# Sums of squares taken over by GpSimd: two feed-forward norms and the gate norm of the first layer

## The chip, the core and the metric

One core of one Trainium2 chip runs one program. The metric is the device time of one execution in microseconds (us); less is better. In what follows PE is TensorE, PEld its weight loads, DVE is VectorE, ACT is ScalarE, POOL is GpSimd, and SP the engine whose queue issues most of the transfers. L984 is line 984 of the kernel before.

## The reference, cut to what matters

Three transformer blocks run one after the other on 256 tokens of 1024 features in float32. The change lies in the first of them, which has two layers. Layer 0 mixes with a state-space part (16 heads, two groups of 512 features) whose output is normed by group, and both layers end with a feed-forward part and a layer norm over the sum:

```python
def layer_norm(x, g, b):
    mu = mean(x); xc = x - mu
    var = mean(xc * xc)
    return xc * rsqrt(var + LN_EPS) * g + b

# layer 0, state-space mixer
y = y * silu(z)
yg = y.reshape(bsz, seqlen, SSD_GROUPS, SSD_INNER // SSD_GROUPS)
yg = yg * rsqrt(mean(yg * yg, axis=-1) + RMS_EPS)

# both layers
x = layer_norm(ALPHA * x + mix, ln_mix_g[i], ln_mix_b[i])
x = layer_norm(ALPHA * x + (silu(x @ w_gate) * (x @ w_up)) @ w_down, ln_ffn_g[i], ln_ffn_b[i])
```

Behind this block come a block with a recurrence, an attention and 32 experts, and a third block with two attentions.

## The kernel before, in words

Features lie on the 128 partitions, so 1024 features are 8 tiles of 128 x 256 (tile, token). A mean over features is a product with a 128 x 128 matrix of ones ("ones", in the tensor `mat`): TensorE adds over the partitions of one tile, and over tiles by accumulating in PSUM. Each float32 product shows as two MATMUL instructions in the trace.

The whole first block is one call of `linear`. SP streams weight panels of 1 MB through a ring of six slots; a panel is requested when the one six places before it has been used. TensorE takes the panels in the order of a list. Beside it ACT and DVE empty the PSUM banks, and generators ("woven" programs) put the other work of each engine between those, each step at a numbered slot; every engine runs its own instructions strictly in the order in which they were written.

**The gate norm of layer 0** (`ssd_layer`). For each of 16 heads POOL makes two products (L1124 of 256 columns, L1126 of 128), which TensorE uses in L936 to L940. ACT squares the eight gated tiles (L1012), each into a tile of `sq` (memory of `first_arena`). TensorE then adds the squares in eight products with ones, four to a group (L984), in the middle of the projection's products (L473). The scaled tiles are needed in the second half of the output projection.

**The feed-forward norms** (`LayerNorm`, those with `split`). The down projection is done with seven half-size products to a panel (`SevenProducts`), three panels to a pair of output tiles. For each panel POOL makes four sums of weights (L631 to L636), TensorE runs the seven products (L433), ACT copies one of them (L652), and DVE combines them: L658, L659, L661, then L664, which raises the signal `combined`; a "keep" (L1183, or L1176 twice at the last panel) adds the result to x. Panel n+1 may open its second PSUM bank only after panel n has been combined.

While the three panels of the last pair run, DVE already centers the first six tiles (L1267) and the last two (L1269), ACT squares the six (L1226), and DVE adds the six squares into one tile with one reduction:

```python
        if self.split:
            self.wait(dve, "squared", 2)
            dve.tensor_reduce(run.shift[:, :], run.sq[:, 0:6, :].rearrange("p t n -> p n t"), AX,
                              ALU.add).then_inc(*self.inc("squares_added_up"))
```

TensorE multiplies this sum with ones (L1196) between the products for the mean (L1199), then the squares of the last two tiles (L1203). The scale is worked out and applied by DVE and ACT, while TensorE runs five panels of another weight matrix (L1364) and then begins the gate projection (L448).

Of the kernel before, what the change touches and what calls it, by code (L numbers as in the profile page):

```python
# [10 lines left out]
ALU = mybir.AluOpType  # L11
ACT = mybir.ActivationFunctionType
AX = mybir.AxisListType.X

P = 128
TOK = 256
# [16 lines left out]
SSD_GROUPS, HPG = 2, 8  # L33
# [121 lines left out]
class Core:  # L155
# [62 lines left out]
    def link(self, which, eng):  # L218

        sig = self.chain[which]  # L220

        def link(ins):
            sig.base += 1
            ins.then_inc(sig.sem, 1)
            eng.wait_ge(sig.sem, sig.base)
        return link
# [556 lines left out]
def ssd_layer(core, run, s):  # L783
    nc, ps = core.nc, core.ps
# [13 lines left out]
    xd, sq, rstd = xbc, z, seg  # L798
# [4 lines left out]
    dtw_loaded, vec_loaded, mat_loaded = core.sem_g, core.sem_h, core.const_loaded  # L803
    x_parts = [core.counter(f"x_part{n}") for n in range(START_PARTS)]
    dt_summed, cond_cleared = core.shared[26:28]

    Z0, C0, H0, B0 = XBC_T, XBC_T + DT, XBC_T + 2 * DT, XBC_T + 3 * DT
    FIRST = 19
# [103 lines left out]
    def tensor(pe):  # L912
        def turn_x(c):
            for t in range(DT):
                mm = pe.transpose(ps[:, 6 + t // 4, (t % 4) * P:(t % 4) * P + P], xbc[:, t, c * P:c * P + P], ident)
            mm.then_inc(x_turned.sem, 1)

        def spread(h):
            if h >= 2:

                pe.wait_ge(seg_ready.sem, seg_ready.at(h - 1))
                pe.wait_ge(exp_ready.sem, exp_ready.at(h - 1))
            if h == 0:
                pe.wait_ge(acs_split.sem, acs_split.at(1))
            pe.matmul(ps[:, 4 + h % 2, 0:TOK], bcast(part_of[:, h:h + 1], [3 * 32, P]), parts[:, :], start=True,
                      stop=True).then_inc(bc_ready.sem, 1)

        def weigh(j):

            pe.wait_ge(w_ready.sem, w_ready.at(2 * j + 2))  # L930
            if j >= 2:

                pe.wait_ge(y_taken.sem, y_taken.at(j - 1))
            pair = [(2 * j + e, ps[HD * e:HD * e + HD, 6 + j % 2, :], wl[:, e, :]) for e in range(2)]
            for h, out, w in pair:
                pe.matmul(out[:, 0:P], xdt[:, 0, h, :], w[:, 0:P], start=True, stop=True)  # L936
            for h, out, w in pair:
                pe.matmul(out[:, P:TOK], xdt[:, 1, h, :], w[:, P:TOK], start=True, stop=False)
            for h, out, w in pair:
                pe.matmul(out[:, P:TOK], hst[:, h // HPG, (h % HPG) * HD:(h % HPG) * HD + HD], w[:, TOK:TOK + P],  # L940
                          start=False, stop=True).then_inc(y_ready.sem, 1)
        for _ in range(14):
            yield
        pe.wait_ge(silu_done.sem, silu_done.at(3))
        pe.wait_ge(decay_done.sem, decay_done.at(1))
        pe.wait_ge(dte_ready.sem, dte_ready.at(1))
        for n, src in enumerate([dt[:, 0:P], dt[:, P:2 * P], acs[:, 0:P], acs[:, P:2 * P], dte[:, :]]):
            pe.transpose(ps[:, 4, 16 * n:16 * n + 16], src, ident[0:16, 0:16])
        for g in range(SSD_GROUPS):
            pe.transpose(ps[:, 4, (g + 1) * P:(g + 2) * P], xbc[:, 8 + g, 0:P], ident)  # L950
        for g in range(SSD_GROUPS):
            for c in range(NB):
                n = g * NB + c
                mm = pe.matmul(ps[:, 5, n * P:n * P + P], xbc[:, 8 + g, c * P:c * P + P],
                               xbc[:, 10 + g, c * P:c * P + P], start=True, stop=True)
        mm.then_inc(small_turned.sem, 1)
        turn_x(0)
        yield
        yield
        pe.wait_ge(x_taken.sem, x_taken.at(1))  # L960
        turn_x(1)
        yield
        yield
        pe.wait_ge(btok_ready.sem, btok_ready.at(1))
        pe.wait_ge(xde_ready.sem, xde_ready.at(1))
        pe.wait_ge(x_taken.sem, x_taken.at(2))
        for g in range(SSD_GROUPS):
            mm = pe.matmul(ps[:, 6 + g, :], btok[:, g, :], xde[:, g * HPG:g * HPG + HPG, :], start=True, stop=True)
        mm.then_inc(state_summed.sem, 1)
        yield  # L970
        pe.wait_ge(cbm_ready.sem, cbm_ready.at(1))
        pe.wait_ge(state_ready.sem, state_ready.at(1))
        for h in range(SSD_HEADS + 2):
            if h >= 3 and h % 2 == 1:
                weigh((h - 3) // 2)
            if h < SSD_HEADS:
                spread(h)
            yield
        yield
        yield  # L980
        pe.wait_ge(squared.sem, squared.at(DT))
        for g in range(SSD_GROUPS):
            for k in range(4):
                mm = pe.matmul(ps[:, 4 + g, 0:TOK], core.m("ones"), sq[:, 4 * g + k, :], start=(k == 0), stop=(k == 3))  # L984
        mm.then_inc(squares_summed.sem, 1)

    def scalar(act):
        for _ in range(6):
# [44 lines left out]
    def vector(dve):  # L1033
# [74 lines left out]
        for t in range(DT):  # L1108
# [3 lines left out]
            if t == 3:  # L1112
                yield

    def gpsimd(pool):
        pool.wait_ge(cbm_ready.sem, cbm_ready.at(1))
        pool.wait_ge(silu_done.sem, silu_done.at(3))
        for h in range(SSD_HEADS):
            g = h // HPG
            pool.wait_ge(exp_ready.sem, exp_ready.at(h + 1))  # L1120
            if h >= 2:

                pool.wait_ge(y_ready.sem, y_ready.at(h - 1))
            pool.tensor_tensor(wl[:, h % 2, 0:TOK], ex[:, h % 2, 0:TOK],  # L1124
                               cbm[:, g * NB:g * NB + NB, :].rearrange("p a b -> p (a b)"), ALU.mult)
            pool.tensor_tensor(wl[:, h % 2, TOK:TOK + P], ex[:, h % 2, TOK:TOK + P],  # L1126
                               xbc[:, 10 + g, P:TOK], ALU.mult).then_inc(w_ready.sem, 1)
        yield

    def xd_ready(pe, k):  # L1130
# [2 lines left out]
    def close():  # L1133
        for part in x_parts:
            part.close(16)
        for sig, n in ((acs_split, 1), (dtw_loaded, 16), (vec_loaded, 16), (mat_loaded, 16), (core.sem_e, 1)):
            sig.close(n)
        for sig, n in zip(core.shared, (1, 1, 1, XBC_T, 3, 1, 1, NB, NB, 1, 1, 1, 1, 1, *(SSD_HEADS,) * 5, DT, DT, DT, 1, 1, 1, DT, 1, 1)):
            sig.close(n)
    programs = ((step_sums, stepped(tensor)), (steps, conditions, stepped(scalar)), (stepped(vector),), (stepped(gpsimd),),  # L1140
# [4 lines left out]
class LayerNorm:  # L1145
# [39 lines left out]
    def tensor(self, pe):  # L1185
        core, ps, x, sq, ones = self.core, self.core.ps, self.core.x, self.run.sq, self.core.m("ones")
# [4 lines left out]
        if self.split:  # L1191
            self.wait(pe, "centered", 2)
            for t in range(4, 8):
                if t == 6:
                    self.wait(pe, "squares_added_up", 1)
                    pe.matmul(ps[:, 5, 0:TOK], ones, self.run.shift[:, :], start=True, stop=False)  # L1196
                if t >= 6:
                    core.wait_tile(pe, self.first + t)
                mm = pe.matmul(ps[:, 4, TOK:], ones, x[:, t, :], start=(t == 4), stop=(t == 7))  # L1199
            mm.then_inc(*self.inc("mean"))  # L1200
            for t in (6, 7):
                self.wait(pe, "squared", t - 3)
                mm = pe.matmul(ps[:, 5, 0:TOK], ones, sq[:, t, :], start=False, stop=(t == 7))  # L1203
            mm.then_inc(*self.inc("power"))
            self.fill(pe, 5)
            return
# [40 lines left out]
    def vector(self, dve):  # L1247
        core, ps, x, run, rstd = self.core, self.core.ps, self.core.x, self.run, self.core.rstd
        link = core.link("dve", dve)
# [17 lines left out]
            dve.tensor_tensor(part, part, across(run.shift, 3), ALU.add).then_inc(*self.inc("centered"))  # L1267
        late = x[:, 6:8, :]
        link(dve.scalar_tensor_tensor(out=late, in0=late, scalar=self.alpha, in1=across(run.shift, 2), op0=ALU.mult, op1=ALU.add))  # L1269
        if self.split:  # L1270
            self.wait(dve, "squared", 2)
            dve.tensor_reduce(run.shift[:, :], run.sq[:, 0:6, :].rearrange("p t n -> p n t"), AX,
                              ALU.add).then_inc(*self.inc("squares_added_up"))
        yield self.first + 6
        if not self.split:
            self.add_last(dve)
# [16 lines left out]
        for k in range(DT):  # L1293
            if k == 4:
                move(4)
            self.wait(dve, "moved", 1 + k // 4)
            dve.scalar_tensor_tensor(out=x[:, k, :], in0=x[:, k, :], scalar=self.g(k), in1=rstd[:, :], op0=ALU.mult,
                                     op1=ALU.mult).then_inc(*self.inc("scaled"))


class LeadingNorm:
# [440 lines left out]
def first_block(core, bias):  # L1742
    nc = core.nc
    with ExitStack() as s:
        run = FirstRun(core, s)
# [91 lines left out]
        def turn_h(name, first):  # L1837
            def program(dve):
                for k0 in range(0, FF_T, KG):
# [14 lines left out]
               weave=Weave((*pe_ssd, *(n.tensor for n in norms), window.tensor, modulation_rest, *(f[0] for f in finishes), leading.tensor),  # L1854
                           (*act_ssd, embedding_loads, *(n.scalar for n in norms), parts_of_bias.scalar, window.scalar, leading.scalar),
                           (*dve_ssd, *(n.vector for n in norms), *turns, parts_of_bias.vector, window.vector, *(f[1] for f in finishes), leading.vector),
                           pool_ssd))
        ssd_close()
        parts_of_bias.close()
        leading.close()  # L1860
# [904 lines left out]
class UnscaledStart:  # L2765
# [36 lines left out]
    def gpsimd(self, pool):  # L2802
        pool.tensor_copy(self.xg[:, :, TOK], self.core.mod3[:, 0:8]).then_inc(*self.inc("columns"))  # L2803
# [1380 lines left out]
```

## Time and profile before

| what | value |
|---|---|
| median of 3 runs | 2286.16 us (2285.6 to 2288.53) |
| the profiled execution | 2286.71 us; its span, first to last instruction, 2285.1 us |
| TensorE busy | 2192.2 us, 96% of the span |
| DVE / ACT / POOL busy | 926.3 / 383.5 / 459.1 us |
| granted TensorE clock, mean | 0.996 |

The profile follows one execution. The 1.6 us between its time and its span lie outside of the recorded instructions. Times in rows are counted from the span's start. A start and a duration stand ahead of each merged group; the end of a matmul is modelled, so spacing is read from the starts.

### The profile page before, as it was taken

The page shows a single profiled execution, that of the slowest core. Times are in us where ns is not written, and L with a number is a line of the kernel's source. Part 1 is how long each engine was busy: PE and PEld are TensorE (multiplying, and loading weights), DVE is VectorE, ACT ScalarE, POOL GpSimd, SP SyncE. Part 2 cuts the span into 40 slices and gives each one's busy share as a digit, 9 for nine tenths or more (in the row PEclk, how much of TensorE's full clock was granted, in tenths as well). Part 3 has the DMA queues.
Part 4 walks back from the last instruction along what each step waited for, and adds up shares of the span by engine and source line. Part 5 has one row for each costly group of instructions (what it writes and reads, how often), then busy time and mean ns, then how long its engine had stood idle before and what let it go on. Part 6 is the DMA issues. An engine that isn't in the chain of part 4 may idle for free. (4 is left out here: it accounts for less than half of the span.)

```text
span 2285.1 us, 35177 instructions
## 1 busy us (share of the span) xinstructions
PE 2192.2 (96%) x14539; PEld 1496.6 (65%) x14539; DVE 926.3 (41%) x1975; ACT 383.5 (17%) x864; POOL 459.1 (20%) x416
## 2 busy tenths in 40 slices
PE   8999999999999998998999999999999999989999
PEld 7888899986799987887633333333333333348887
DVE  4242465645444564626333333222333322245332
ACT  2210221124111023225200000000000000022331
POOL 0120598820088851022000000000000000001200
PEclk9999999999999999999999999999999999999999
DMA  7434744465754454323699999999999999982522
GB/s 267 144 129 147 242 166 158 172 225 199 313 207 167 165 182 161 130 112 117 257 421 427 427 428 429 427 427 428 402 429 428 428 428 428 427 342 102 179 71 102
DMA packets 62307, 619.23 MB, mean 271 GB/s; under 512 B 6928, under 2 KB 8208, under 8 KB 13712
## 3 DMA queue, kind: packets, MB, share of 16 engines
q1 hardware_dynamic: 60336, 612.13, 67.4%
q10 hardware_dynamic: 1856, 5.45, 0.7%
q8 instruction: 87, 1.43, 0.2%
q14 instruction: 28, 0.23, 0.0%
HBM read 616.50 MB, written 1.05 MB: 270 GB/s over the span
## 5 line engine op out<-in xcount | busy, mean ns | idle before, releaser
L2986 PE MATMUL ps<-expert_ring,moe_xg 128*64 128x512 f32 x1280 | 281.8, 593 | 9.8 <-DMA expert_ring<-we_dram 9.6
L3032 PE MATMUL ps<-expert_ring,mix_y 128*64 128x512 f32 x1024 | 228.6, 596 | 11.8 <-DMA expert_ring<-we_dram 11.8
L2986 PEld LDWEIGHTS ps<-expert_ring,moe_xg 128*64 128x64 f32 x1280 | 90.5, 137 | 189.8 <-issue 167.2
L473 PE MATMUL ps<-x_res,ring 128*128 128x256 f32 x896 | 200.4, 382 | 6.5 <-DMA x_res<-x_dram 6.5
L3298 DVE TENSOR_SCALAR mix_y<-ps 128x512 f32<-128x512 f32 x32 | 22.1, 692 | 421.5 <-PE ps L2986 421.5
L473 PEld LDWEIGHTS ps<-x_res,ring 128*128 128x128 f32 x896 | 168.9, 191 | 32.3 <-DMA ring<-w_in_dram 5.9
L2803 POOL COPY unscaled_x<-modulations 128x8 f32<-128x8 f32 x1 | 0.2, 198 | 935.3 <-POOLq L3087 935.3
L2986 PE MATMUL ps<-ring,moe_xg 128*64 128x512 f32 x768 | 168.2, 593 | 0.5 <-DVE moe_xg L2947 0.3
L3032 PEld LDWEIGHTS ps<-expert_ring,mix_y 128*64 128x64 f32 x1024 | 69.8, 137 | 148.4 <-issue 126.6
L631 POOL TENSOR_TENSOR seven_weights<-ring 128x512 f32<-128x512 f32 (+1 forms) x72 | 94.1, 1307 | 323.8 <-DVE seven_x_turned L647 287.0
L3200 ACT ACTIVATE mix_y<-mix_y 128x512 f32<-128x512 f32 x32 | 20.1, 630 | 740.6 <-DVE mix_y L3298 740.6
L473 PE MATMUL ps<-third_h,ring 128*128 128x256 f32 x576 | 128.3, 380 | 0.0
L2986 PEld LDWEIGHTS ps<-ring,moe_xg 128*64 128x64 f32 x768 | 54.6, 137 | 105.3 <-issue 99.0
L473 PEld LDWEIGHTS ps<-third_h,ring 128*128 128x128 f32 x576 | 108.5, 190 | 15.8 <-issue 1.5
L632 POOL TENSOR_TENSOR ring<-ring 128x512 f32<-128x512 f32 (+1 forms) x72 | 105.2, 1462 | 0.0
L433 PE MATMUL ps<-x_res,ring 128*128 128x128 f32 x768 | 102.1, 276 | 0.2
L433 PE MATMUL ps<-seven_x_turned,seven_weights 128*128 128x128 f32 x768 | 102.1, 276 | 0.2
L433 PE MATMUL ps<-seven_x_turned,ring 128*128 128x128 f32 x768 | 101.7, 275 | 0.2
L473 PE MATMUL ps<-expert_ring,ring 128*128 128x256 f32 x416 | 96.5, 390 | 4.3 <-ACT expert_ring L282 4.3
L2971 DVE SCALAR_TENSOR_TENSOR x_res<-ps,modulations,x_res 128x256 f32<-128x256 f32 x248 | 99.7, 475 | 0.0
L634 POOL TENSOR_TENSOR seven_weights<-seven_weights,ring 128x512 f32<-128x512 f32 (+1 forms) x72 | 98.2, 1364 | 0.0
L433 PEld LDWEIGHTS ps<-x_res,ring 128*128 128x128 f32 x768 | 93.7, 192 | 1.9 <-issue 0.8
(630 smaller groups left out, 3332.0 us busy)
## 6 DMA issues: line engine op xcount, KB each, us to landing
expert_ring<-we_dram SPq DMA_DIRECT2D x144, 2048.0 KB, 22.9
ring<-we_dram SPq DMA_DIRECT2D x47, 2048.0 KB, 25.8
ring<-w_in_dram SPq DMA_DIRECT2D x54, 1024.0 KB, 5.0
ring<-ffn_up_dram SPq DMA_DIRECT2D x44, 1024.0 KB, 4.9
ring<-ada_dram SPq DMA_DIRECT2D x36, 1024.0 KB, 5.0
ring<-w_out_dram SPq DMA_DIRECT2D x16, 1024.0 KB, 5.0
ring<-ffn_dn_dram SPq DMA_DIRECT2D x16, 1024.0 KB, 4.9
ring<-ple_g_dram SPq DMA_DIRECT2D x8, 1024.0 KB, 7.4
```

Of the source, the lines that this page charges most:

```text
L433: mm = pe.matmul(core.ps[:, bank, at:at + P], seven.weight(w, f, half, product, p), seven.moving(panel, sources[panel], k0, half, product, ...
L473: mm = pe.matmul(core.ps[:, bank_of[n, c], 0:TOK], held, moved, start=(k0 + k == 0), stop=(k0 + k == kt[panel] - 1))
L631: pool.tensor_tensor(s1, a21, a22, ALU.add).then_inc(summed.sem, 1)
L632: pool.tensor_tensor(a21, a11, a21, ALU.subtract).then_inc(summed.sem, 1)
L634: pool.tensor_tensor(s2, s1, a11, ALU.subtract).then_inc(summed.sem, 1)
L2803: pool.tensor_copy(self.xg[:, :, TOK], self.core.mod3[:, 0:8]).then_inc(*self.inc("columns"))
L2971: ins = dve.scalar_tensor_tensor(out=x[:, k, :], in0=ps[:, 2 + 2 * i + q, t * TOK:t * TOK + TOK], scalar=gate[:, k:k + 1], in1=x[:, k, :], ...
L2986: mm = pe.matmul(ps[out, bank, :], xg[:, j % 4, j // 4, :], w[:, bank * D + at:bank * D + at + 512], start=False, stop=(j == 7))
L3032: mm = pe.matmul(ps[out, 2, :], hidt[:, at_k:at_k + S], w[:, i * D + at:i * D + at + 512], start=False, stop=(k == DT - 1))
L3200: act.activation(sg[:, :], glu[:, :], ACT.Sigmoid, scale=SWIGLU_ALPHA).then_inc(sig_ready.sem, 1)
L3298: dve.tensor_scalar(glu[:, :], ps[:, 0, :], SWIGLU_LIMIT, None, ALU.min).then_inc(glu_ready.sem, 1)
```

## The change

In the gate norm GpSimd adds squares: tiles 1, 2 and 3 into tile 0 and tiles 5 and 6 into tile 4. Three of the additions stand inside the loop over the heads, after heads 8, 10 and 12, two after the loop. TensorE is left with three products: tile 0 for the first group, tiles 4 and 7 for the second. In the two feed-forward norms the reduction leaves DVE; GpSimd adds the six squares by three instructions (three tiles onto three, then one onto one twice), and TensorE multiplies the sum where it now lies, in tile 0 of `sq`.

```diff
@@ ssd_layer, tensor
+        pe.wait_ge(squares_added.sem, squares_added.at(5))
+        pe.matmul(ps[:, 4, 0:TOK], core.m("ones"), sq[:, 0, :], start=True, stop=True)
+        pe.matmul(ps[:, 5, 0:TOK], core.m("ones"), sq[:, 4, :], start=True, stop=False)
         pe.wait_ge(squared.sem, squared.at(DT))
-        for g in range(SSD_GROUPS):
-            for k in range(4):
-                mm = pe.matmul(ps[:, 4 + g, 0:TOK], core.m("ones"), sq[:, 4 * g + k, :], start=(k == 0), stop=(k == 3))
-        mm.then_inc(squares_summed.sem, 1)
+        pe.matmul(ps[:, 5, 0:TOK], core.m("ones"), sq[:, 7, :], start=False, stop=True).then_inc(squares_summed.sem, 1)
@@ ssd_layer, GpSimd
+    def add_square(pool, to, k):
+        n = {1: 0, 2: 1, 3: 2, 5: 3, 6: 4}[k]
+        pool.wait_ge(squared.sem, squared.at(k + 1))
+        if n > 0:
+            pool.wait_ge(squares_added.sem, squares_added.at(n))
+        pool.tensor_tensor(sq[:, to, :], sq[:, to, :], sq[:, k, :], ALU.add).then_inc(squares_added.sem, 1)
...
+            if h in (8, 10, 12):
+                add_square(pool, 0, h // 2 - 3)
+        for k in (5, 6):
+            add_square(pool, 4, k)
@@ LayerNorm, tensor
-                    pe.matmul(ps[:, 5, 0:TOK], ones, self.run.shift[:, :], start=True, stop=False)
+                    pe.matmul(ps[:, 5, 0:TOK], ones, sq[:, 0, :], start=True, stop=False)
@@ LayerNorm, vector
-        if self.split:
-            self.wait(dve, "squared", 2)
-            dve.tensor_reduce(run.shift[:, :], run.sq[:, 0:6, :].rearrange("p t n -> p n t"), AX,
-                              ALU.add).then_inc(*self.inc("squares_added_up"))
@@ LayerNorm
+    def gpsimd(self, pool):
+        sq = self.run.sq
+        if self.split:
+            yield self.first + 6
+            link = self.core.link("pool", pool)
+            self.wait(pool, "squared", 2)
+            link(pool.tensor_tensor(sq[:, 0:3, :], sq[:, 0:3, :], sq[:, 3:6, :], ALU.add))
+            link(pool.tensor_tensor(sq[:, 0, :], sq[:, 0, :], sq[:, 1, :], ALU.add))
+            pool.tensor_tensor(sq[:, 0, :], sq[:, 0, :], sq[:, 2, :], ALU.add).then_inc(*self.inc("squares_added_up"))
```

In the order of instructions this shows at three places. The lines below the change's first addition have higher numbers in the changed kernel (L1269 becomes L1282, L1183 becomes L1196, L1199 becomes L1212).

First VectorE in the last pair of the down projection, before:

```order
L1176 TENSOR_TENSOR x_res<-x_res,seven_stage 128x256 x2
L1264 TENSOR_SCALAR ln_shift<-ps 128x256
L1267 TENSOR_TENSOR x_res<-x_res,ln_shift 128x768 x2
L1269 SCALAR_TENSOR_TENSOR x_res<-x_res,ln_shift 128x512
L1272 TENSOR_REDUCE ln_shift<-ln_sq 128x256
L658 TENSOR_TENSOR seven_second<-seven_part,ps 128x128
L659 TENSOR_TENSOR seven_part<-seven_second,ps 128x256
L661 TENSOR_TENSOR seven_stage<-seven_part,ps 128x128
L664 TENSOR_TENSOR seven_stage<-seven_part,ps 128x384
L1183 TENSOR_TENSOR x_res<-x_res,seven_stage 128x512
```

The same place of VectorE in the changed kernel:

```order
L1280 TENSOR_TENSOR x_res<-x_res,ln_shift 128x768 x2
L1282 SCALAR_TENSOR_TENSOR x_res<-x_res,ln_shift 128x512
L658 TENSOR_TENSOR seven_second<-seven_part,ps 128x128
L659 TENSOR_TENSOR seven_part<-seven_second,ps 128x256
L661 TENSOR_TENSOR seven_stage<-seven_part,ps 128x128
L664 TENSOR_TENSOR seven_stage<-seven_part,ps 128x384
L1196 TENSOR_TENSOR x_res<-x_res,seven_stage 128x512
```

The reduction has gone, so the combination of the last pair's first panel stands right behind the centering of the last two tiles.

GpSimd at the end of the down projection, in the changed kernel (before, the last L636 of the down projection is followed at once by the L631 of the next projection):

```order
L631 TENSOR_TENSOR seven_weights<-ring 128x384
L632 TENSOR_TENSOR ring<-ring 128x3x128
L634 TENSOR_TENSOR seven_weights<-seven_weights,ring 128x384
L636 TENSOR_TENSOR seven_weights<-ring,seven_weights 128x384
L1316 TENSOR_TENSOR ln_sq<-ln_sq 128x768
L1317 TENSOR_TENSOR ln_sq<-ln_sq 128x256
L1318 TENSOR_TENSOR ln_sq<-ln_sq 128x256
L631 TENSOR_TENSOR seven_weights<-ring 128x512
```

The three additions stand behind all sums of weights of the down projection and ahead of those of the gate projection.

GpSimd in the loop over the heads, heads 8 to 11 of the changed kernel, where L1121 is the new addition:

```order
L1132 TENSOR_TENSOR first_arena<-first_arena,cbm 128x256
L1134 TENSOR_TENSOR first_arena<-first_arena 128x128
L1121 TENSOR_TENSOR first_arena<-first_arena 128x256
L1132 TENSOR_TENSOR first_arena<-first_arena,cbm 128x256
L1134 TENSOR_TENSOR first_arena<-first_arena 128x128
L1132 TENSOR_TENSOR first_arena<-first_arena,cbm 128x256
L1134 TENSOR_TENSOR first_arena<-first_arena 128x128
L1121 TENSOR_TENSOR first_arena<-first_arena 128x256
```

One addition stands between the products of head 8 and those of head 9, and so on; before, the pairs follow each other without it.

## Rows read from the trace of the kernel before

**Rows 1.** The page: busy time, share of span, instructions of each engine.

```profile
PE 2192.2 (96%) x14539; PEld 1496.6 (65%) x14539; DVE 926.3 (41%) x1975; ACT 383.5 (17%) x864; POOL 459.1 (20%) x416
```

**Rows 2.** Waits of PE, whole span: who waited for whom, us in total, times, longest.

```profile
PE ps L3032 <- DMA expert_ring<-we_dram: 11.8, 16, 1.3
PE ps L2986 <- DMA expert_ring<-we_dram: 9.6, 8, 1.3
PE ps L433 <- DVE seven_stage L664: 4.7, 2, 2.4
```

**Rows 3.** Timeline of PE, gate norm: start, duration, [idle before <- releaser].

```profile
164.86 3.62 PE L984 MATMUL ps<-first_arena,mat 128*128 128x256 f32 x16
168.31 7.93 PE L473 MATMUL ps<-x_res,ring 128*128 128x256 f32 x36
```

**Rows 4.** Timeline of POOL, heads 8 and 9 and the last.

```profile
122.54 1.00 POOL L1124 TENSOR_TENSOR first_arena<-first_arena,cbm 128x256 f32<-128x256 f32 x1 [5.49 <-PE ps L940]
123.51 0.63 POOL L1126 TENSOR_TENSOR first_arena<-first_arena 128x128 f32<-128x128 f32 x1
125.16 0.73 POOL L1124 TENSOR_TENSOR first_arena<-first_arena,cbm 128x256 f32<-128x256 f32 x1 [1.02 <-ACT first_arena L1019]
...
149.98 0.46 POOL L1126 TENSOR_TENSOR first_arena<-first_arena 128x128 f32<-128x128 f32 x1
```

**Rows 5.** Timeline of PE, heads 8 and 9.

```profile
129.57 0.44 PE L936 MATMUL ps<-first_arena 128*64 128x128 f32 x4
```

**Rows 6.** Timeline of ACT, the square of tile 6.

```profile
153.21 0.42 ACT L1012 ACTIVATE first_arena<-first_arena 128x256 f32<-128x256 f32 x1 [3.69 <-DVE first_arena L1088]
```

**Rows 7.** Timeline of PE, last pair of the first down projection.

```profile
445.29 1.06 PE L433 MATMUL ps<-seven_h_turned,seven_weights 128*128 128x128 f32 x8
...
447.08 1.06 PE L433 MATMUL ps<-seven_h_turned,seven_weights 128*128 128x128 f32 x8
450.51 1.16 PE L433 MATMUL ps<-first_arena,ring 128*128 128x128 f32 x8 [2.38 <-DVE seven_stage L664]
451.51 1.06 PE L433 MATMUL ps<-first_arena,seven_weights 128*128 128x128 f32 x8
...
458.85 0.59 PE L1196 MATMUL ps<-ln_shift,mat 128*128 128x256 f32 x2
```

**Rows 8.** Timeline of DVE, same stretch.

```profile
438.50 2.05 DVE L1176 TENSOR_TENSOR x_res<-x_res,seven_stage 128x256 f32<-128x256 f32 x2
...
444.37 1.76 DVE L1269 SCALAR_TENSOR_TENSOR x_res<-x_res,ln_shift 128x512 f32<-128x512 f32 x1
446.17 2.85 DVE L1272 TENSOR_REDUCE ln_shift<-ln_sq 128x256 f32<-128x1536 f32 x1
448.93 0.28 DVE L658 TENSOR_TENSOR seven_second<-seven_part,ps 128x128 f32<-128x128 f32 x1
...
449.91 0.55 DVE L664 TENSOR_TENSOR seven_stage<-seven_part,ps 128x384 f32<-128x384 f32 x1
450.49 0.69 DVE L1183 TENSOR_TENSOR x_res<-x_res,seven_stage 128x512 f32<-128x512 f32 x1
...
458.77 0.76 DVE L1176 TENSOR_TENSOR x_res<-x_res,seven_stage 128x256 f32<-128x256 f32 x2
```

**Rows 9.** Timeline of POOL, same stretch.

```profile
443.72 1.88 POOL L636 TENSOR_TENSOR seven_weights<-ring,seven_weights 128x512 f32<-128x512 f32 x1
...
447.92 1.00 POOL L634 TENSOR_TENSOR seven_weights<-seven_weights,ring 128x384 f32<-128x384 f32 x1
449.00 1.00 POOL L636 TENSOR_TENSOR seven_weights<-ring,seven_weights 128x384 f32<-128x384 f32 x1
472.41 1.27 POOL L631 TENSOR_TENSOR seven_weights<-ring 128x512 f32<-128x512 f32 x1 [22.41 <-DVE seven_x_turned L647]
```

**Rows 10.** Stretch with the experts: busy us by engine, PEclk, DMA share, GB/s.

```profile
1140.00:1960.00 820.00, 784.21 (x3938) 291.16 (x3936) 254.56 (x642) 52.89 (x87) 0.00 (x0) 1.00 1.00 426
```

**Rows 11.** Waits of SP's queue, whole span.

```profile
SPq L3435 <- PE ps L2157: 42.2, 1, 42.2
```

More of the change, by code:

```diff
@@ L805, in ssd_layer @@
     dt_summed, cond_cleared = core.shared[26:28]
+    squares_added = core.counter("squares_added")
     Z0, C0, H0, B0 = XBC_T, XBC_T + DT, XBC_T + 2 * DT, XBC_T + 3 * DT
@@ L1137, in close @@
             sig.close(n)
+        squares_added.close(5)
         for sig, n in zip(core.shared, (1, 1, 1, XBC_T, 3, 1, 1, NB, NB, 1, 1, 1, 1, 1, *(SSD_HEADS,) * 5, DT, DT, DT, 1, 1, 1, DT, 1, 1)):
@@ L1856, in first_block @@
                            (*dve_ssd, *(n.vector for n in norms), *turns, parts_of_bias.vector, window.vector, *(f[1] for f in finishes), leading.vector),
-                           pool_ssd))
+                           (*pool_ssd, *(n.gpsimd for n in norms))))
         ssd_close()
```

## The prediction

> **What bounds the kernel now.** The first thing to read is the busy time by engine [rows 1]: TensorE is busy for 2192.2 us of the span, 96%. Seen over the whole program the other engines therefore matter only where TensorE waits for them, so the second view is the list of TensorE's waits [rows 2]. Long waits on transfers stand there, all in the experts, and one entry lies in the changed code: L433 waits for the combination L664 on VectorE, 2 times, 4.7 us in total. Both belong to the feed-forward norms. TensorE has no wait in the neighbourhood of the gate norm: L984 begins at 164.86 and L473 follows at 168.31 with no idle time ahead of either [rows 3]. So the change has to be costed in two ways. In the gate norm TensorE itself is the bound, and products that it no longer makes are time saved. In the feed-forward norms it waits for VectorE, and what counts is when L664 is done.
>
> The timeline of TensorE and that of VectorE beside it show the wait [rows 7, 8]. Product group 447.08 is the last that fits ahead of the bank that the first panel of the pair still holds; the next begins at 450.51 with 2.38 us of idle ahead of it. VectorE has been busy without a gap all this time: L1269 ends at 444.37 + 1.76 = 446.13, then the reduction L1272 runs for 2.85 us, and only then come L658 (448.93) to L664, done at 449.91 + 0.55 = 450.46. TensorE resumes 0.05 us later. The reduction is not urgent: its result is used by L1196 at 458.85, 9.8 us after it is ready. It delays something urgent because it stands ahead of it on the same engine.
>
> **The gate norm on TensorE.** Eight products are 16 instructions, which take 168.31 - 164.86 = 3.45 us, 0.2156 us each [rows 3]. Five products go, 10 instructions: 10 x 0.2156 = **2.16 us**. What follows on TensorE has no wait, so this is kept.
>
> The new wait ahead of the three products costs nothing if the additions are done in time. The last one needs the square of tile 6, which ACT ends at 153.21 + 0.42 = 153.63 [rows 6], and an addition of 256 columns is taken as L1124, which has as many and took 0.73 or 1.00 us [rows 4]. So all are done by 154.7, and TensorE comes at 164.86: 10 us of cover. If a later square were the last one needed, the wait would be for that square as it was before.
>
> The three additions inside the loop over the heads stand ahead of the products of the next head. Head 8 ends at 123.51 + 0.63 = 124.14, and head 9 begins at 125.16 after a wait of 1.02 us for ACT [rows 4]. An addition of 0.73 to 1.00 us fits into this gap, within 0.1 us. Were it longer, head 9 would be late, and TensorE would feel that once L936 is: it takes this pair's products at 129.57 [rows 5], while head 9 is done at about 126.4. So there are 3.2 us of cover, three times an addition. Cost: none. The two behind the loop follow the last head's work, which ends at 150.44 [rows 4], and nothing but the later sums of weights is queued behind them.
>
> **The feed-forward norms on VectorE.** Without L1272, L658 can start where the reduction started, at 446.17: ACT's copy and TensorE's products of that panel are done by then, since nothing but the reduction held it back. From L658's start to L664's end are 450.46 - 448.93 = 1.53 us, so the panel is combined at 447.70, and TensorE may go on at 447.75. When would it want to? Two groups of products without a wait take 447.08 - 445.29 = 1.79 us [rows 7], 0.9 each, so the group behind 447.08 is due at 447.97. That is 0.2 us after it is allowed. The stall goes as a whole: from 447.08 to 451.51, two groups, are 4.43 us, and would be 1.79. Saved: **2.64 us**. Of this 2.38 is the idle time and 0.26 the slow start behind it. The second norm has the rest of the waits, 4.7 - 2.38 = 2.32 us [rows 2]; with the same slow start of 0.26 it saves **2.58 us**.
>
> **The feed-forward norms on GpSimd.** The trace shows no addition of 768 columns there. One of 384 took 1.00 us and one of 512 took 1.27, both with VectorE out of the way [rows 9]; that is 0.27 us for each 128 columns, so 768 would take 1.27 + 2 x 0.27 = 1.81. The two of 256 are 0.73 each [rows 4]. Between instructions that wait for each other lie 449.00 - 448.92 = 0.08 us [rows 9]. The three: 1.81 + 0.73 + 0.73 + 0.16 = 3.4 us. That is the lower bound. Beside a VectorE instruction with two operands in SBUF, L1269, a sum of 512 took 1.88 us in place of 1.27, 1.48 times as long [rows 8, 9]; were all three slowed so, they would take 5.1 us, the upper bound. I take 4.0, nearer the lower one, since VectorE has only one such instruction, L1183, in that stretch.
>
> They can start when the last sum of weights is done, at 449.00 + 1.00 = 450.0 in the trace before. L1183, which moves from 450.49 to 447.74, now falls on those sums and may add up to 0.5 us. So the additions end between 453.4 and 455.6, by my value at 454.3. Their user, L1196, comes at 458.85 - 2.64 = 456.2. The cover is 0.6 to 2.8 us, and the price of the addition on the path is nothing. Behind them on GpSimd stands L631 of the next projection, which waited 22.4 us until 472.41 [rows 9].
>
> A rule of the Trainium skill speaks against this move. The page "GPSIMD Engine Reference", section 3.1, has GpSimd at about 2.6 cycles an element against one on VectorE and keeps to VectorE for elementwise work. From its 2.6 cycles at 1.2 GHz the three additions would be 1280 x 2.17 ns = 2.8 us, an estimate by that page, against 3.4 to 5.1 by the rows; the reduction on VectorE was 2.85. By that rule the work should stay where it is; the saving would be none and the sum 2.16 us. By the rows it is not quicker on GpSimd either, but the saving rests on which engine TensorE waits for, and the sum is the one below. If the slower engine were late, the last rival would hold.
>
> **The sum.** 2.16 + 2.64 + 2.58 = 7.38 us. The profiled execution took 2286.71 us, so the sum gives 2279.3; the median before is 0.55 us lower, which gives 2278.8. I forecast **2279.0 us**, 0.31% less. About 0.2%, 4.6 us, is what a measurement of this kernel can tell from no change, so the forecast is clear of it by 2.8 us.
>
> **Rivals.** *A shorter stall is left.* L664 is expected 0.2 us ahead of need. If L658 to L664 run slower beside GpSimd's sums of weights, which they now meet, or if the restart costs its 0.26 us in any case, 0.3 to 1.3 us stay per norm: the time is 2279.9 to 2281.9. For it speaks that L1269 and L1183 have very different times for 512 columns, 1.76 and 0.69 [rows 8]; against it that L658 to L664 read one operand from PSUM, and that the 1.53 us which I use for them were taken beside L636 of GpSimd, which ran from 449.00 to 450.00 [rows 9]. Chance 0.13.
>
> *The additions meet the last keep.* The two L1176 of the last panel take 0.76 us when GpSimd is idle, and took 2.05 while it was busy [rows 8]. TensorE's next product waits for them. If the additions still run at 458.77 - 2.64 = 456.1, each norm loses up to 1.29 us: 2279.0 + 2.6 = 2281.6. They would have to take 5.6 us or more from 450.5, over my upper bound. Chance 0.06.
>
> *The gain is given back later.* The experts run for 820 us at a DMA share of 1.00 and 426 GB/s [rows 10]; were their stream's begin fixed by the clock and not by TensorE, an earlier first block would only wait longer there, and between a third of the gain and none of it would be left: 2284.3 to 2286.7. For it speaks that share, and 11.8 + 9.6 us of waits for expert weights [rows 2]. Against it: SP's queue itself waits for TensorE's progress ahead of the stream, once for 42.2 us at L3435 [rows 11], so the stream would start earlier by as much. Chance 0.11.
>
> *The sum comes late, and the kernel is slower.* L1196 stands in TensorE's queue, and the rest of the norm with all that follows stands behind it. Each us by which the additions end after 456.2 is a us lost, in both norms. The gain of 7.38 is gone when each is late by 3.7 us, at 459.9, so when the three take over 9.4 us from 450.5, nearly twice my upper bound; beyond that, say 12 us, the time is 2286.2 + 5.2 = 2291. Chance 0.03.
>
> **How the numbers follow.** The forecast has 0.65, with a range of its own from 2277.3 to 2280.7: the sum from either base, and some tenths of a us for wakes and transfers. The rivals have 0.13, 0.06, 0.11 and 0.03; 0.02 is left for anything else. From 2276.8 to 2282.2 lie the forecast and the first two rivals, 0.84, less a little for the spread of the runs before (2285.6 to 2288.53): about 0.8. Faster by over 0.2% means below 2281.6: nearly all of the forecast and two thirds of the first two rivals, 0.77. Within 0.2%: the third rival and the remainder, 0.19. Slower: 0.04.
>
> **What would show it.** Right: six instructions with ones in the gate norm, L473 following after about 1.3 us; L433 without a wait for L664; the additions on GpSimd done about 2 us ahead of the product that takes them; and a distance between the gate norm and the experts that is 5.2 us shorter. Wrong: a wait of TensorE on GpSimd's sum, a wait for L664 that is still there, or more waiting for expert weights than 21 us.

## The result and the profile after

The changed kernel takes 2275.45 us (median of 5 runs, 2274.03 to 2278.02) against 2286.16 us before (5 runs, 2285.6 to 2291.21). The ratio is 0.9949, 95% interval 0.9938 to 0.996: 9 to 14 us less. The forecast was 2279.0, from 2276.8 to 2282.2. The direction was right; the gain was larger than the range allowed for.

At the changed places the profile after shows what the prediction described. TensorE at the gate norm (start, duration, [idle before]):

```profile
164.60 0.59 PE L983 MATMUL ps<-first_arena,mat 128*128 128x256 f32 x2
165.03 0.59 PE L984 MATMUL ps<-first_arena,mat 128*128 128x256 f32 x2
165.46 0.59 PE L986 MATMUL ps<-first_arena,mat 128*128 128x256 f32 x2
165.89 9.44 PE L473 MATMUL ps<-x_res,ring 128*128 128x256 f32 x43
```

Six instructions take 165.89 - 164.60 = 1.29 us in place of 3.45 [rows 3]: 2.16 us saved, as worked out. GpSimd (its product lines are now L1132 and L1134) adds in the gap after head 8, and the last addition ends 10 us ahead of TensorE:

```profile
123.25 0.63 POOL L1134 TENSOR_TENSOR first_arena<-first_arena 128x128 f32<-128x128 f32 x1
123.85 0.72 POOL L1121 TENSOR_TENSOR first_arena<-first_arena 128x256 f32<-128x256 f32 x1
124.91 0.72 POOL L1132 TENSOR_TENSOR first_arena<-first_arena,cbm 128x256 f32<-128x256 f32 x1 [0.34 <-ACT first_arena L1020]
...
153.67 0.72 POOL L1121 TENSOR_TENSOR first_arena<-first_arena 128x256 f32<-128x256 f32 x1 [2.81 <-ACT first_arena L1013]
```

Head 9 still waits for ACT, not for the addition [rows 4].

TensorE in the last pair of the first down projection:

```profile
435.28 0.60 PE L1202 MATMUL ps<-ln_offset,mat 128*128 128x256 f32 x2
...
444.64 1.06 PE L433 MATMUL ps<-seven_h_turned,seven_weights 128*128 128x128 f32 x8
445.54 1.06 PE L433 MATMUL ps<-first_arena,ring 128*128 128x128 f32 x8
446.43 1.06 PE L433 MATMUL ps<-first_arena,seven_weights 128*128 128x128 f32 x8
...
453.77 0.60 PE L1209 MATMUL ps<-ln_sq,mat 128*128 128x256 f32 x2
...
460.70 7.14 PE L448 MATMUL ps<-x_res,ring 128*128 128x256 f32 x32
```

The group at 445.54 follows without idle time where 2.38 us stood [rows 7]. VectorE shows why:

```profile
441.94 1.76 DVE L1282 SCALAR_TENSOR_TENSOR x_res<-x_res,ln_shift 128x512 f32<-128x512 f32 x1
443.74 0.29 DVE L658 TENSOR_TENSOR seven_second<-seven_part,ps 128x128 f32<-128x128 f32 x1
...
444.72 0.55 DVE L664 TENSOR_TENSOR seven_stage<-seven_part,ps 128x384 f32<-128x384 f32 x1
```

L664 ends at 445.27, 0.27 us ahead of need (0.2 forecast). And GpSimd:

```profile
447.01 1.00 POOL L636 TENSOR_TENSOR seven_weights<-ring,seven_weights 128x384 f32<-128x384 f32 x1
447.96 1.81 POOL L1316 TENSOR_TENSOR ln_sq<-ln_sq 128x768 f32<-128x768 f32 x1
449.85 1.05 POOL L1317 TENSOR_TENSOR ln_sq<-ln_sq 128x256 f32<-128x256 f32 x1
450.99 0.72 POOL L1318 TENSOR_TENSOR ln_sq<-ln_sq 128x256 f32<-128x256 f32 x1
467.33 1.27 POOL L631 TENSOR_TENSOR seven_weights<-ring 128x512 f32<-128x512 f32 x1 [15.62 <-DVE seven_x_turned L647]
```

The additions take 3.75 us, 447.96 to 451.71, and TensorE takes the sum at 453.77: 2.1 us of cover. From the product L1202 to the gate projection L448 are 460.70 - 435.28 = 25.42 us. Before, where the same product was L1189, they were 465.78 - 437.71 = 28.07:

```profile
437.71 0.60 PE L1189 MATMUL ps<-ln_offset,mat 128*128 128x256 f32 x2
...
465.78 7.14 PE L448 MATMUL ps<-x_res,ring 128*128 128x256 f32 x32
```

So 2.65 us are saved, and 2.62 in the second norm (28.04 against 25.42). Nothing is given back in the experts, which run as before [rows 2, 10]:

```profile
PE ps L3052 <- DMA expert_ring<-we_dram: 11.6, 15, 1.3
PE ps L3006 <- DMA expert_ring<-we_dram: 9.9, 8, 1.4
```

Together 7.43 us, against a forecast sum of 7.38. But the spans of the two profiles differ by 2285.1 - 2273.7 = 11.4 us. The other 4 us lie where nothing was changed: about 1.9 us between 575 and 587, 1.0 between 870 and 895, and smaller amounts at the program's start and near 1050 us. At the first two the granted clock differs. In the profile before (us, PE, PEld, DVE, ACT and POOL busy, PEclk, DMA share, GB/s):

```profile
582.20:585.50 3.30, 3.30 (x9) 2.64 (x8) 0.00 (x0) 0.00 (x0) 0.00 (x0) 0.50 1.00 422
886.00:892.70 6.70, 5.35 (x13) 4.32 (x14) 3.29 (x9) 3.30 (x8) 0.00 (x0) 0.50 0.24 78
```

and at the corresponding places in the profile after:

```profile
577.00:580.50 3.50, 3.50 (x18) 3.09 (x17) 0.35 (x1) 0.00 (x0) 0.00 (x0) 1.00 1.02 419
877.70:881.00 3.30, 3.26 (x8) 2.66 (x9) 2.16 (x7) 2.69 (x7) 0.00 (x0) 0.50 0.42 145
881.10:884.50 3.40, 3.40 (x17) 2.99 (x17) 0.88 (x2) 1.40 (x2) 0.00 (x0) 1.00 0.00 0
```

A PEclk of 0.50 is the lower level, 1.2 GHz. In both kernels TensorE was idle just before these places, 1.4 us at the first and 4.3 us at the second, yet in one execution the clock fell and in the other not, or for less long. This was the question for the experiments: is the missing part of the gain the clock, and does the change have a hand in it?

### The profile page after: what moved, and what is told of

The parts are those of the page before. It is cut to its first block and busy times, and to the rows that moved or that the text cites. A ratio compares the mean times of both kernels' runs of the same rounds, so it can differ in the third digit from the quotient of the medians.

```text
span 2273.7 us, 35170 instructions
## 1 busy us (share of the span) xinstructions
PE 2187.3 (96%) x14529; PEld 1494.1 (66%) x14529; DVE 922.2 (41%) x1973; ACT 383.3 (17%) x864; POOL 470.2 (21%) x427
## 5 line engine op out<-in xcount | busy, mean ns | idle before, releaser
L631 POOL TENSOR_TENSOR seven_weights<-ring 128x512 f32<-128x512 f32 (+1 forms) x72 | 94.0, 1305 | 302.1 <-DVE seven_x_turned L647 265.2
```

The source lines that it names most:

```text
L631: pool.tensor_tensor(s1, a21, a22, ALU.add).then_inc(summed.sem, 1)
```

## The experiments

Each kernel was timed beside the kernel before on the same chip; the ratio is to those runs.

**The kernel before again.** No edit.

> The kernel before, unchanged, to see what differs between executions of one program. Theory A (the part of the gain that the prediction missed, about 3.6 us of span, comes from TensorE's clock: the profile before has stretches at 1.2 GHz behind short idle places that the profile after lacks, and these come and go with the moment at which the idle place falls): ratio 1.000, but the stretches at 1.2 GHz differ from the first profile in number or length, by about 1.7 us of time for each. Theory B (the missed part is work of the additions, so a given program always has it): the same stretches at the same places as in the first profile, and a mean granted clock of 0.996 in every run.

Measured: ratio 1.0003 (0.9995 to 1.0012), 2289.3 us in 11 runs, and 2288.54 in 24 runs of the kernel before beside it (2284.42 to 2292.45), so the three runs before the prediction, 2286.16, lay low. Its profile has stretches at 1.2 GHz near 451, 584, 830, 891 and 1123 us, where the first profile has them near 582, 886 and 1070. Two of them, at 451 and 830, stand right behind the norms' stalls:

```profile
440.00:447.90 7.90, 7.90 (x72) 7.81 (x70) 7.80 (x6) 1.85 (x3) 7.82 (x7) 1.00 0.53 196
451.10:454.40 3.30, 3.30 (x17) 3.30 (x17) 0.98 (x3) 0.00 (x0) 0.00 (x0) 0.50 0.00 0
830.00:833.20 3.20, 3.20 (x17) 3.20 (x16) 0.71 (x2) 0.00 (x0) 0.00 (x0) 0.50 0.00 0
```

TensorE in this profile:

```profile
446.94 1.06 PE L433 MATMUL ps<-seven_h_turned,seven_weights 128*128 128x128 f32 x8
450.38 1.50 PE L433 MATMUL ps<-first_arena,ring 128*128 128x128 f32 x8 [2.38 <-DVE seven_stage L664]
451.67 1.92 PE L433 MATMUL ps<-first_arena,seven_weights 128*128 128x128 f32 x8
453.38 1.57 PE L433 MATMUL ps<-seven_h_turned,ring 128*128 128x128 f32 x8
454.79 0.83 PE L433 MATMUL ps<-first_arena,ring 128*128 128x128 f32 x6
```

The idle time is the same 2.38 us, but the three groups behind it take 454.79 - 450.38 = 4.41 us. In the first profile of the same kernel they took 453.29 - 450.51 = 2.78, at full clock (the start of the group behind them, then the stretch):

```profile
453.29 0.83 PE L433 MATMUL ps<-first_arena,ring 128*128 128x128 f32 x6
451.10:454.40 3.30, 3.30 (x32) 3.30 (x31) 1.95 (x6) 0.00 (x0) 0.00 (x0) 1.00 0.00 0
```

So the time behind the stall is 1.6 us longer in some executions than in others. Theory A had only chance in mind; theory B, the same stretches always, falls.

**The two parts alone.** The gate norm as changed with the feed-forward norms as before, and the reverse; the edits are the parts of the diff shown.

> The gate norm's part alone: five additions on GpSimd and three products, the feed-forward norms as before. Both theories: the start of the projection behind the products comes 2.15 us earlier, and nothing else before 582 us changes. Theory A: 2.2 us less, and besides that steps of up to 1.7 us either way for stretches at 1.2 GHz, 2281 to 2286 us. Theory B, if the missed part belongs to the gate norm: 2.2 + 3.6 = 5.8 us less, 2280.3 us; if it belongs to the other part: 2284.0.

> The feed-forward norms' part alone: three additions on GpSimd in place of the reduction, the gate norm with eight products as before. Both theories: no wait for L664, 2.65 us less in each norm, 5.3 us in all. Theory A: 2280.9 us, with steps of up to 1.7 us for the clock. Theory B, if the missed part belongs to these norms: 5.3 + 3.6 = 8.9 us less, 2277.3.

Measured: 0.9989 (0.998 to 0.9997), 2.5 us less, for the gate norm, and 0.9972 (0.9961 to 0.9983), 6.4 us less, for the feed-forward norms; 2.2 and 5.3 were expected by the rows. In the profile of the first both stalls are there, and both are followed by 1.2 GHz:

```profile
448.80:452.10 3.30, 3.30 (x18) 3.30 (x17) 0.71 (x2) 0.00 (x0) 0.00 (x0) 0.50 0.00 0
824.30:827.60 3.30, 3.30 (x18) 3.30 (x17) 1.11 (x4) 0.00 (x0) 0.00 (x0) 0.50 0.00 0
```

In the second there is neither stall, and no stretch at 1.2 GHz at the norms. The parts add up to 8.9 us, against 11.2 (8 to 14) for both together in the next run. What each part saves beyond the rows, 0.3 and 1.1 us, is less than the uncertainty of about 2 us either way, so these times alone do not tell to which part the surplus belongs.

**The changed kernel again.** No edit.

> The changed kernel, unchanged, beside the others on the same chip. Theory A: about 7.5 us less by the two parts and 0 to 4 us by the clock, and the stretches at 1.2 GHz are not those of its first profile in each run. Theory B: 11 us less again, with the two stretches of its first profile.

Measured: 0.9951 (0.9939 to 0.9964), 2277.21 us. Its profile has stretches at 1.2 GHz near 566, 876 and 1061 us, the first of which the first profile of this kernel lacks, but none at the norms.

**The stall filled.** From here on theory C: the stall brings the lower clock in part of the executions, and the change saves this too.

```diff
+                        if product == 2 and seven.keepers[panel] is not None and j == 3 and k0 == KG:
+                            for _ in range(5):
+                                pe.matmul(core.ps[:, 7, 0:TOK], core.m("ones"), core.mat[:, 0:TOK], start=True, stop=True)
                         if product in seven.OPENS:
                             wait_bank(pe, n, c)
```

> The kernel before with TensorE kept at work in the stall: at the place where it waits for L664 in the last pair of each down projection it first makes five products with ones, 10 instructions or 2.16 us, into a PSUM bank that nobody reads. The reduction stays where it was. Theory C (the stall has a second price: in part of the executions TensorE is given 1.2 GHz right behind it, as at 451 and 830 us in the second profile of the kernel before, and the change removes this too): the idle time of 2.4 us shrinks to 0.4 or less, no stretch at 1.2 GHz begins between 445 and 460 or between 820 and 840 us, and the time is 1 to 3 us below the kernel before. Theory D (the stretches come by chance and have nothing to do with this stall): the time of the kernel before, and the stretches still occur there in about four of six norms, as in the profiles so far.

Measured: 0.9988 (0.9979 to 0.9997), 2285.63 against 2288.06 us, though TensorE does more and L664 comes no earlier (the five products stand in the first row, the group behind the stall in the second):

```profile
447.81 2.32 PE L429 MATMUL ps<-mat 128*128 128x256 f32 x10
450.36 1.16 PE L436 MATMUL ps<-first_arena,ring 128*128 128x128 f32 x8 [0.23 <-DVE seven_stage L667]
```

These rows are TensorE's, and the lines below the insertion have numbers higher by three. The stretch behind the filled gap, with columns as in the stretches above:

```profile
451.40:455.00 3.60, 3.60 (x35) 3.60 (x34) 1.94 (x4) 0.00 (x0) 0.00 (x0) 1.00 0.20 27
```

The same time passes until the panel is combined, but no stretch at 1.2 GHz follows, here or at the second norm. Since nothing that TensorE waits for came earlier, the 2.7 us (0.7 to 4.8) are what the clock gave back. The mean granted clock points the same way, 0.9966 over the 11 executions against 0.9961 over 21 of the kernel before. Theory C holds; D, pure chance, had forecast no change.

**The reduction later on the same engine.** GpSimd adds nothing in the feed-forward norms; VectorE reduces behind the first keep.

```diff
+        kept = dve.tensor_tensor(x, x, part, ALU.add)
+        if j == 3 and k0 == 0:
+            run = self.run
+            self.wait(dve, "squared", 2)
+            dve.tensor_reduce(run.shift[:, :], run.sq[:, 0:6, :].rearrange("p t n -> p n t"), AX,
+                              ALU.add).then_inc(*self.inc("squares_added_up"))
+        return kept
```

> The gate norm as changed; in the feed-forward norms the reduction stays on VectorE but stands behind the first panel's keep, so behind what TensorE waits for, and GpSimd adds nothing. If what counts is only the order on VectorE: no wait for L664, as the second panel's combination is then done about 0.4 us ahead of need, and the time of the changed kernel within 1 us. If taking the work off VectorE is what counts (it delays the next combination): a wait of 1 to 2.5 us one panel later, and a time about 2 to 5 us above the changed kernel.

Measured: 0.9949 (0.9935 to 0.9962), 2275.17 us: the whole gain. VectorE:

```profile
444.42 0.55 DVE L664 TENSOR_TENSOR seven_stage<-seven_part,ps 128x384 f32<-128x384 f32 x1
445.00 0.77 DVE L1196 TENSOR_TENSOR x_res<-x_res,seven_stage 128x512 f32<-128x512 f32 x1
445.69 2.85 DVE L1200 TENSOR_REDUCE ln_shift<-ln_sq 128x256 f32<-128x1536 f32 x1
...
449.44 0.55 DVE L664 TENSOR_TENSOR seven_stage<-seven_part,ps 128x384 f32<-128x384 f32 x1
```

The second L664 ends at 449.99, where TensorE opens that bank at 450.60: no wait. So in these norms it is the order on VectorE that counts, not the engine that adds.

**The additions late.** Two more additions of 768 columns on GpSimd ahead of the three.

```diff
+            for _ in range(2):
+                link(pool.tensor_tensor(self.run.gate[:, 0:3, :], sq[:, 0:3, :], sq[:, 3:6, :], ALU.add))
             link(pool.tensor_tensor(sq[:, 0:3, :], sq[:, 0:3, :], sq[:, 3:6, :], ALU.add))
```

> The changed kernel with two more additions of 768 columns on GpSimd ahead of the three, whose results nobody reads. The sum is then ready 2 x 1.89 = 3.8 us later, at about 455.5 us where TensorE wants it at 453.8. If the cover of about 2 us that the profile after shows is real, TensorE waits 1.7 us per norm: 3.5 us more than the changed kernel, and up to 1.7 us more per norm if the clock falls behind the new wait. If GpSimd's end is not on the path at all: no change.

Measured: 0.9977 (0.9968 to 0.9986), 2282.42 us, 5 to 7 us above the changed kernel in its own comparisons. The wait is the expected one:

```profile
458.22 0.70 PE L1209 MATMUL ps<-ln_sq,mat 128*128 128x256 f32 x2 [1.84 <-POOL ln_sq L1320]
```

A sum that is 3.8 us late costs 1.8 us of waiting, so the cover of 2 us is real. 3.7 us are the two waits. What the rest is stays open: in this one profile no stretch at 1.2 GHz follows them, and the one that other profiles lack lies at the kernel's start (granted clock 0.53 from 11.3 to 14.9 us), ahead of everything that was changed.

**The fill moved.** In the two other layer norms:

```diff
-        self.fill(pe, 1)
         core.wait_tile(pe, self.first + 7)
...
-        self.fill(pe, 4)
+        self.fill(pe, 5)
```

> The changed kernel, and in the two other layer norms the one panel of other work that TensorE runs ahead of the product for the mean is moved behind the last square, where four stand already. The mean and what follows come 1.0 us earlier, and the wait of 1.36 us at L448 in each of these norms shrinks to 0.4: 2.0 us less than the changed kernel. If the last tile's addition is not ready by then, part of the 1.0 us comes back as a wait at the mean.

Measured: 0.995 (0.9937 to 0.9964), 2275.23 us. The wait at L448, 2.7 us in the changed kernel, is 1.0 in this one's list of TensorE's waits:

```profile
PE ps L448 <- ACT x_res L1247: 1.0, 2, 0.5
```

Between the first product of such a norm, L1221, and L448 are 7.4 us in place of 8.6, 1.2 us less in each. By the time alone it can't be told from the changed kernel.

**Both together, beside the kernel before and the changed one.** The reduction later and the fill moved in one kernel; the kernel before twice, one profile each; the changed kernel, no edit.

> The reduction later on VectorE and the one panel of other work moved behind the last square, together, with the gate norm as changed. By the profiles of the two parts: the down projection's norms as in the changed kernel, and 1.0 us less in each of the two other norms, so 2.0 us below the changed kernel run beside it, about 2274 us, if the clock falls as often in both.

> One more profile of the kernel before, for the count. Theory C (a stretch at 1.2 GHz follows the stall of a norm in about two norms of three): one or two such stretches, at about 451 and 830 us, each making the gap between the groups around it 1.5 us longer. Theory D: none, as in every profile of a kernel without the stall.

> The same again: by theory C one or two stretches at 1.2 GHz right behind the norms' stalls, by theory D none.

> The changed kernel beside the combination on one chip. Theory C: no stretch at 1.2 GHz at 445 to 455 or 820 to 830 us, and about 10.5 us below the kernel before (7.4 by the rows, 3 by the clock). Theory D: 7.4 us below it, when enough executions are taken.

Measured: the combination 0.9939 (0.9925 to 0.9952), 2274.04 us, the lowest of all; the changed kernel beside it 0.995 (0.9936 to 0.9964), 2276.3 us; the kernel before 2289.67 us. The 2.3 us between the first two fit the 2.0 expected, but their intervals overlap. For the changed kernel theory C expected 10.5 us less and theory D 7.4; 8 to 15 were measured, which takes in the first and not the second. Of the two profiles of the kernel before, the first is of an execution of 2286.2 us and has one of the stretches, at the second norm:

```profile
451.10:454.40 3.30, 3.30 (x32) 3.30 (x31) 1.95 (x6) 0.00 (x0) 0.00 (x0) 1.00 0.00 0
825.20:828.40 3.20, 3.20 (x17) 3.20 (x16) 0.71 (x2) 0.00 (x0) 0.00 (x0) 0.50 0.00 0
```

The second is of an execution of 2289.71 us and has both:

```profile
451.90:455.10 3.20, 3.20 (x17) 3.20 (x16) 0.49 (x2) 0.00 (x0) 0.00 (x0) 0.50 0.00 0
827.40:830.60 3.20, 3.20 (x17) 3.20 (x16) 1.19 (x4) 0.00 (x0) 0.00 (x0) 0.50 0.00 0
```

The count over all profiles: with the stall as before, 7 of 10 norms are followed by 1.2 GHz (0 and 2, 1, 2 in the four profiles of the kernel before, 2 with the gate norm alone). Without the stall, or with TensorE kept at work in it, 0 of 16; the two norms with late additions, which have a wait of their own, are not in this count.

## Why the prediction was wrong

*What bounds the kernel*: right. TensorE's list of waits named the one entry, and the timelines of TensorE and VectorE the reason.

*The gate norm*: right, 2.16 us worked out and 2.16 found; its three covers held.

*The feed-forward norms on VectorE*: this is the step that failed. That the stall goes was right, but the term was mis-sized, because the stall was priced at its idle time and nothing was put down for the clock behind it. "The stall goes as a whole ... Saved: 2.64 us. Of this 2.38 is the idle time and 0.26 the slow start behind it." Between the two profiles used, 2.65 and 2.62 were saved. But that profile of the kernel before is the one of four in which no stretch at 1.2 GHz follows either stall. In 7 of 10 norms it does, for 1.6 us more. So a norm saves 2.6 + 0.7 x 1.6 = 3.7 us on average, an estimate, and the sum is 2.2 + 2 x 3.7 = 9.6 in place of 7.4. That lies within the measured 9 to 14, 8 to 14 and 8 to 15 us of the three comparisons, at their lower end.

About 2 us more, by the middle of these intervals, stay open. The clock does not seem to hold them: its mean was 0.99597 over 67 executions of the kernel before and 0.99673 over 15 of the changed one, and 0.00076 of 2285 us is 1.7 us, about what the count gives. Leaving out the last microseconds of the program, the stretches at 1.2 GHz away from the two norms add up to 10.2 us per profile in both kernels, on average over four and three profiles. The prediction's own sign was a way from the gate norm to the experts that is 5.2 us shorter; between the first two profiles it became 1128.14 - 168.31 = 959.83 us before and 1116.74 - 165.89 = 950.85 after, 9.0 us shorter, of which the norms hold 5.3. In that pair the rest lies at unchanged places, near 580, 885 and 1050 us, and no run ties it to the change.

*GpSimd's price*: within its bounds. An addition of 768 columns took the 1.81 us worked out, the three 3.75 us against a chosen 4.0, the cover was 2.1 us against 0.6 to 2.8. One reading under it was wrong: the sums of 384 columns in 1.00 us were not taken with VectorE out of the way, as the reduction L1272 ran beside the first of them and L658 to L664 beside the second [rows 8, 9]; the estimate from them held all the same. The rule that speaks for VectorE (the Trainium skill, "GPSIMD Engine Reference", section 3.1) agrees with the trace in so far as GpSimd is not the quicker engine, 3.75 us against the reduction's 2.85; the 2.8 us estimated from its figure came out as 3.75. But the work did not have to stay on VectorE: with the additions on GpSimd the kernel took 2275.45 to 2277.21 us, with the reduction placed later on VectorE 2275.17.

*The rivals*: none of them came. The gain was not given back later, the keeps were not met, the sum was not late; the run with the additions delayed shows that a late sum would have cost TensorE the waits that the last rival counts, 1.8 us in each norm there. The rival that was missing is that of a stall that costs more than its idle time.

*The range*: it was made from the bounds of one execution's sum and a base of three runs. The same kernel took from 2284.4 to 2292.5 us in 24 runs, a spread as large as the forecast gain. The changed kernel took 2277.21 and 2276.3 us in its later comparisons, the first inside the range and the second below it; but there the kernel before took 2288.54 and 2289.67, and the ratios again give about 11 us less.

## What to carry to other kernels

An instruction whose result is not urgent should not stand in an in-order queue ahead of one that TensorE waits for; moving it behind was worth as much here as moving it to another engine, and the result's user tells how far it may go. A stall of TensorE can cost its idle time and, in part of the executions, a stretch at the lower clock behind it: before a stall is priced from one profile, look at the granted clock behind other stalls in it (here 0.50 at 582 us, behind 1.4 us), and take a second profile.

## What the runs showed of the hardware

Right behind an idle time of 2.4 us TensorE was given 1.2 GHz in 7 of 10 cases. With 2.3 us of products in this gap the clock stayed at 2.4 GHz in both of 2, and the kernel was 2.7 us faster (0.7 to 4.8). The same program met the lower clock at different places from one execution to the next. The Trainium skill's page "TensorE: Matmul & The Clock Gate", Part 1, says of the gate's watch on TensorE that it runs free of the program, so that the same kernel shows different numbers of slow products at its start from run to run. The four profiles of the kernel before show the like behind a stall, with 0, 2, 1 and 2 slow stretches behind the two norms' stalls.
